# Memory keys and values of a decoder step from one 512-column product instead of two separate projections

## The chip, the cores and the metric

One Trainium2 chip, one of its cores. The metric is the device time of one execution in microseconds, median of the runs shown; engines are named as in the profile: PE (TensorE products), PEld (its weight loads), DVE (VectorE), ACT (ScalarE), POOL (GpSimd), SP (SyncE, which here only issues DMAs).

## The reference, cut to what matters

A two-layer decoder step for 256 prompt tokens and 8 x 4 sampled tokens. Each layer has a mixer (block attention, a gated linear recurrence, a short convolution), a cross attention into 256 memory tokens, and a gated MLP. The change concerns the memory keys and values, which are inputs of the cross attention and outputs of the step:

```python
D_MODEL = 1024; N_MEM = 256; XA_HEADS = 4; XA_HEAD_DIM = 64   # XA_WIDTH = 256
def memory_kv(mem, g, wk, wv):
    m = rmsnorm(mem, g)
    return ((m @ wk).reshape(B, N_MEM, XA_HEADS, XA_HEAD_DIM),
            (m @ wv).reshape(B, N_MEM, XA_HEADS, XA_HEAD_DIM))

def cross_attn(x, g, wq, wo, mk, mv):
    q = (rmsnorm(x, g) @ wq).reshape(B, T, XA_HEADS, XA_HEAD_DIM)
    s = jnp.einsum('bthd,bmhd->bhtm', q, mk) * XA_HEAD_DIM ** -0.5
    o = jnp.einsum('bhtm,bmhd->bthd', softmax(s), mv).reshape(B, T, XA_WIDTH)
    return o @ wo
```

## The kernel before, in words

Every engine walks the same list of steps (`layer_schedule`), written out by hand. A step marked "D" or "A" fills one of the eight PSUM banks on PE and is emptied by DVE or by ACT; "op" steps use no bank. PE fills the banks in the order of the list, round and round; DVE and ACT empty theirs strictly in the order of the list as well (`take` on ACT: wait for the fill, copy). So an engine that waits for one step holds back everything that stands behind it in its own list.

The steps at the end of the mixer, in their order, are: `cross`, **mk 0**, `ao` 3 (last attention output), `turn_ke`, `conv`, **mk 1**, `st` 0 (probabilities of the sampled tokens turned over on PE), `ho` 0 and 1 (recurrence outputs), `ss` 1 (scores of the second half of the sampled heads), `hn` 0 and 1 (per-head norm: PE sums squares, ACT guesses the root, DVE refines it), `so` 0 (sampled attention output), `st` 1, **mv 0**, six `split_mixed` (ACT rounds a piece of the mixed activations to fp32r, DVE forms the rest), **mv 1**, `round`/`rest` out 0 (the same split for the first weight piece of the output projection), `so` 1, two more `split_mixed`, `hstate`, and then `out` 0 to 7, the output projection. On ACT the two root guesses of `hn` stand ahead of the copies of `so` 0 and `st` 1:

```python
                elif step == "ssq" or step == "hn":
                    wait_emptied(act, l, step, *args)
                    guess()
```

`so` 1 on PE needs what ACT copied for `st` 1 (`probsT`):

```python
                elif step == "so":
                    p = args[0]
                    wait_emptied(pe, l, "st", p)
```

`mk` m computes 128 rows of the transposed keys `mkT` (weights stationary, the 256 memory tokens `mg` moving). `mv` t computes the values of 128 tokens (tokens stationary, two weight pieces of 128 columns moving, one after the other). `turn_mk`, after the output projection, turns `mkT` over into `mko`, the keys as they are stored. The weights come in pieces of 128 columns through four slots of `ring`; SP loads a piece when the step that used the slot before it is done (`piece_use`). One fp32 product in the code is two records in the trace.

Of the kernel before, what the change touches and what calls it, by code (L numbers as in the profile page):

```python
# [35 lines left out]
P = 128  # L36
# [3 lines left out]
N_MEM = 256  # L40
# [5 lines left out]
KT_D = D_MODEL // P  # L46
# [14 lines left out]
          + [("mk", (0,)), ("mk", (1,)), ("mv", (1,)), ("mv", (1,))]  # L61
          + [("out", (m,)) for m in range(8)] + [("xq", (0,)), ("xq", (1,))])
IN_PIECES = 2 * len(IN_CHUNKS)
P_MK, P_MV, P_OUT, P_XQ = IN_PIECES, IN_PIECES + 2, IN_PIECES + 4, IN_PIECES + 12
# [76 lines left out]
def layer_schedule(l):  # L141
# [5 lines left out]
    def a(who, step, *args):  # L147
        s.append((step, args, who))
# [115 lines left out]
    a("A", "mk", 0)  # L264
# [6 lines left out]
    a("A", "mk", 1)  # L271
# [9 lines left out]
    a("A", "mv", 0)  # L281
    for k in (6, 7, 4, 5, 0, 1):
        a("op", "split_mixed", k)
    a("A", "mv", 1)
# [131 lines left out]
def decoder_kernel(nc, a, out):  # L416
# [4 lines left out]
    with ExitStack() as ctx:  # L421
# [14 lines left out]
        ring = as_f32["ring"]  # L436
# [180 lines left out]
        def fill_no(l, step, *args):  # L617
            return banks.of[l, step, args] + 1
# [5 lines left out]
        def wait_emptied(eng, l, step, *args):  # L624

            who, count = banks.before[banks.of[l, step, args]]
            eng.wait_ge(emptied[who], count)

        def bank(l, step, *args):
            return ps[:, banks.of[l, step, args] % 8, :]  # L630
# [12 lines left out]
        def piece_use(l, p):  # L643

            kind, args = PIECES[p]
            return fill_no(l, kind, *args)
# [85 lines left out]
        def _(pool):  # L732
# [34 lines left out]
            for l, step, args, who in banks.steps:  # L767
# [36 lines left out]
                elif (step, args) == ("turn_mk", (1,)):  # L804
                    wait_emptied(pool, l, "turn_mk", 1)
                    store(mem_k_prompt[l, 0].rearrange("(t p) h d -> p t (h d)", p=P), mko)
                elif (step, args) == ("mv", (1,)):
                    wait_emptied(pool, l, "mv", 1)
# [121 lines left out]
        def _(act):  # L930
# [13 lines left out]
            def take(l, step, args, dst, src):  # L944
                act.wait_ge(filled, fill_no(l, step, *args))
                return nc.scalar.copy(dst, src)
# [22 lines left out]
            for l, step, args, who in banks.emptying_steps:  # L969
# [53 lines left out]
                elif step == "mk":  # L1023
                    take(l, step, args, mkT[:, args[0]], bank(l, step, *args)[:, 0:N_MEM]).then_inc(emptied["A"], 1)
                elif step == "mv":
                    if l and args[0] == 0:
                        act.wait_ge(stored, 16 * l * STORES_LAYER)
                    take(l, step, args, mv[:, args[0]], bank(l, step, *args)[:, 0:256]).then_inc(emptied["A"], 1)
                elif step == "turn_mk":
                    take(l, step, args, mko[:, args[0]], bank(l, step, *args)[:, 0:256]).then_inc(emptied["A"], 1)  # L1030
# [153 lines left out]
        def _(pe):  # L1184
# [10 lines left out]
            def whole(l, p):  # L1195

                pe.wait_ge(piece_in[p % 4], piece_count[l, p])
                return piece[p % 4].rearrange("p (k c) -> p k c", c=P)
# [31 lines left out]
            for l, step, args, who in banks.steps:  # L1230
# [77 lines left out]
                elif step == "mk":  # L1308
                    m = args[0]
                    w = whole(l, P_MK + m)  # L1310
                    for k in range(KT_D):
                        pe.wait_ge(s["mg_odd" if k % 2 else "mg_even"], KT_D // 2 * l + k // 2 + 1)
                        last = mm(o[:, 0:N_MEM], w[:, k], mg[:, k], start=k == 0, stop=k == KT_D - 1)  # L1313
                elif step == "mv":
                    t = args[0]
                    for c in (0, 1):
                        w = whole(l, P_MV + c)
                        for k in range(KT_D):
                            last = mm(o[:, P * c:P * c + P], mg[:, k, P * t:P * t + P], w[:, k], start=k == 0, stop=k == KT_D - 1)  # L1319
                elif step == "turn_mk":  # L1320
                    wait_emptied(pe, l, "mk", 1)
                    last = turn(o, mkT[:, :, P * args[0]:P * args[0] + P], P)
# [126 lines left out]
                elif step == "xs":  # L1449
                    h = args[0]  # L1450
                    wait_emptied(pe, l, "xq", 1)
                    r = slice(64 * (h % 2), 64 * (h % 2) + 64)
# [480 lines left out]
```

## Time and profile before

| what | value |
|---|---|
| median of 3 runs | 1012.09 us (1011.86 to 1013.77) |
| span of the profiled execution | 1012.0 us |
| PE busy | 932.8 us (92%) |
| PEld busy | 869.0 us (86%) |
| DVE, POOL, ACT busy | 680.2, 460.2, 435.5 us |
| mean granted PE clock | 0.950 of 2.4 GHz |

The profiled execution's span lies within 0.2 us of the fastest timed run and 0.1 us under the median, so its durations can be added to the median as they are. A row of the timeline gives the start, the time to the end of the last of the merged instructions, engine, line, operation, output and inputs, the form and the count; in brackets stands idle time ahead of it and what ended that. The granted clock 1.00 is 2.4 GHz and 0.50 is 1.2 GHz.

### The profile page before, as it was taken

What the parts mean: (1) busy time and instruction counts of PE and PEld (TensorE: products, weight loads), DVE (VectorE), ACT (ScalarE), POOL (GpSimd) and SP (SyncE); (2) the same over time, 40 slices, a digit from 0 to 9 for tenths busy, and PEclk for the clock granted to TensorE, in tenths of its full rate; (3) what the DMA queues carried; (4) which work ended last, traced back from release to release, by engine and by line L of the source; (5) the groups of instructions that cost most, each with busy time, mean ns of one, the idle gap of its engine ahead of it and who ended that gap; (6) DMA issues with size and microseconds to landing.
All of it is one profiled execution on the core that took longest, in us unless ns stands there. A gap on an engine that the chain in (4) does not pass through costs nothing.

```text
span 1012.0 us, 17881 instructions
## 1 busy us (share of the span) xinstructions
PE 932.8 (92%) x6566; PEld 869.0 (86%) x6566; DVE 680.2 (67%) x1260; ACT 435.5 (43%) x728; POOL 460.2 (45%) x701
## 2 busy tenths in 40 slices
PE   6889999998988889889989999999898899898996
PEld 4889988986788888889989998898588888888996
DVE  5567863654459999984455886276345999999533
ACT  4543541434545454444444254143355454453432
POOL 1412310422347777767651231043134777777651
PEclk9989997998689999999999999889868999999999
DMA  8745521566145454445557552139704454453442
GB/s 250 192 114 149 161 72 34 143 183 199 34 118 141 127 159 131 139 143 167 158 147 181 166 166 82 42 98 229 199 1 125 126 163 129 135 158 115 157 146 64
DMA packets 209409, 137.71 MB, mean 136 GB/s; under 512 B 23475, under 2 KB 202203, under 8 KB 209323
## 3 DMA queue, kind: packets, MB, share of 16 engines
q1 hardware_dynamic: 199904, 111.11, 39.2%
q0 software_dynamic: 8288, 22.85, 7.8%
q10 hardware_dynamic: 1131, 2.62, 0.7%
q8 instruction: 53, 0.87, 0.4%
q14 instruction: 33, 0.27, 0.1%
HBM read 131.11 MB, written 5.44 MB: 135 GB/s over the span
## 4 chain that ended last, share of the span: by engine, by line
PE 59%; POOL 16%; ACT 9%; issue 8%; DVE 4%; DMA 1%; POOLq 1%; DVEq 1%; ACTq 0%; SPq 0%
PE banks L1219 12%; PE banks L1220 11%; PE banks L1221 11%; POOL ring_r L875 10%; ACT keysT_r L1116 3%; ACT vals_r L1116 3%; POOL phase L909 3%; PE banks L1397 3%; PE banks L1479 2%; PE banks L1362 2%; PE banks L1319 2%; PE banks L1214 2%; POOL phase L902 1%; PE banks L1447 1%; PE banks L1313 1%
## 5 line engine op out<-in xcount | busy, mean ns | idle before, releaser
L1221 PE MATMUL banks<-mix_r,ring_r 128*128 128x288 f32 x1008 | 302.1, 300 | 0.0
L1894 DVE SCALAR_TENSOR_TENSOR phase<-phase,fpar 128x304 f32<-128x304 f32 x176 | 196.6, 1157 | 4.0 <-issue 0.4
L1221 PEld LDWEIGHTS banks<-mix_r,ring_r 128*128 128x128 f32 x1008 | 195.3, 194 | 0.0
L1219 PE MATMUL banks<-mix_r,ring_r 128*128 128x288 f32 x480 | 151.6, 316 | 9.0 <-issue 6.6
L875 POOL TENSOR_TENSOR ring_r<-ring,keysT_r 128x1024 fp32r<-128x1024 f32 (+2 forms) x36 | 98.9, 2746 | 52.2 <-ACT keysT_r L1116 48.4
L1220 PE MATMUL banks<-XG_r,keysT_r 128*128 128x288 f32 x384 | 115.3, 300 | 0.0
L1219 PEld LDWEIGHTS banks<-mix_r,ring_r 128*128 128x128 f32 x480 | 94.3, 196 | 15.4 <-issue 12.0
L1220 PE MATMUL banks<-XG_r,ring_r 128*128 128x288 f32 x352 | 107.0, 304 | 0.0
L1219 PE MATMUL banks<-mix_r,keysT_r 128*128 128x288 f32 x288 | 89.2, 310 | 18.3 <-POOL ring_r L875 17.0
L1116 ACT CAST ring_r<-ring 128x1024 fp32r<-128x1024 f32 x60 | 62.5, 1046 | 97.9 <-DMA ring<-in_w_in 71.6
L1221 PE MATMUL banks<-phase_r,ring_r 128*128 128x288 f32 x352 | 103.1, 293 | 0.0
L1220 PE MATMUL banks<-XG_r,vals_r 128*128 128x288 f32 x320 | 94.4, 295 | 0.0
L875 POOL TENSOR_TENSOR ring_r<-ring,vals_r 128x1024 fp32r<-128x1024 f32 (+2 forms) x32 | 84.5, 2641 | 12.5 <-ACT vals_r L1116 8.0
L1219 PE MATMUL banks<-mix_r,vals_r 128*128 128x288 f32 x240 | 72.2, 301 | 15.8 <-POOL ring_r L875 15.8
L1630 DVE TENSOR_TENSOR ring_r<-ring,ring_r 128x1024 fp32r<-128x1024 f32 x60 | 74.7, 1247 | 14.5 <-ACT ring_r L1116 14.1
L1162 ACT ACTIVATE phase<-phase 128x304 f32<-128x304 f32 x44 | 20.2, 460 | 136.0 <-DVE phase L1894 136.0
L1116 ACT CAST keysT_r<-ring 128x2048 fp32r<-128x2048 f32 (+1 forms) x36 | 66.8, 1861 | 22.1 <-DMA ring<-in_w_down 22.1
L1219 PEld LDWEIGHTS banks<-mix_r,keysT_r 128*128 128x128 f32 x288 | 55.5, 193 | 23.1 <-issue 21.1
L1630 DVE TENSOR_TENSOR ring_r<-ring,keysT_r 128x1024 fp32r<-128x1024 f32 (+1 forms) x36 | 43.7, 1213 | 47.0 <-ACT keysT_r L1116 47.0
L1220 PEld LDWEIGHTS banks<-XG_r,keysT_r 128*128 128x128 f32 x384 | 74.1, 193 | 0.2
L1220 PEld LDWEIGHTS banks<-XG_r,ring_r 128*128 128x128 f32 x352 | 69.3, 197 | 0.2
L909 POOL COPY phase<-phase 128x2 f32<-128x2 f32 x88 | 31.3, 356 | 83.1 <-DVE phase L1886 82.9
(298 smaller groups left out, 2311.7 us busy)
## 6 DMA issues: line engine op xcount, KB each, us to landing
ring<-in_w_up SPq DMA_DIRECT2D x88, 512.0 KB, 5.1
ring<-in_w_in SPq DMA_DIRECT2D x36, 512.0 KB, 3.9
ring<-in_w_down SPq DMA_DIRECT2D x16, 1024.0 KB, 5.2
ring<-in_w_down SPq DMA_DIRECT2D x8, 768.0 KB, 4.9
rawk<-in_cache_k POOLq DMA_DIRECT2D x32, 128.0 KB, 2.6
vals<-in_cache_v POOLq DMA_DIRECT2D x32, 128.0 KB, 2.4
ring<-in_w_in SPq DMA_DIRECT2D x16, 256.0 KB, 4.0
rawk<-in_cache_mem_k POOLq DMA_DIRECT2D x16, 256.0 KB, 4.7
```

Source lines behind the costliest of these rows:

```text
L875: g_.tensor_tensor(lo[:, cols], both[:, cols], hi_part[:, cols].bitcast(F32), ALU.subtract).then_inc(w_lo_pool, 1)
L909: g_.tensor_copy(ulast[:, j, g, 0:2], u[:, 256:258])
L1116: nc.scalar.copy(hi_part[:, 0:tiles * width], both[:, 0:tiles * width]).then_inc(w_hi, 1)
L1214: last = mm(out_[:, 0:N], w[:, k, cols], xg(l, stage, k), start=k == 0, stop=k == KT_D - 1)
L1219: mm(out_, hi_w, hi_x, start=start, stop=False)
L1220: mm(out_, hi_w, lo_x, start=False, stop=False)
L1221: return mm(out_, lo_w, hi_x, start=False, stop=stop)
L1319: last = mm(o[:, P * c:P * c + P], mg[:, k, P * t:P * t + P], w[:, k], start=k == 0, stop=k == KT_D - 1)
L1362: last = mm(o[:, 0:256], qs[:, P * b:P * b + P], keysT[:, p, b], start=b == 0, stop=b == 7)
L1397: last = mm(o[0:n, at:at + n // 2], hk[r, p, c], q, start=True, stop=True)
L1630: v.tensor_tensor(lo[:, cols], both[:, cols], hi_part[:, cols].bitcast(F32), ALU.subtract).then_inc(w_lo_dve, 1)
L1894: last = v.scalar_tensor_tensor(out=y[ab][:, 0:304], in0=uab[i % 2][ab][:, w:304 + w], scalar=fpar[:, 3 * l + w, c:c + 1], in1=y[ab][:, 0: ...
```

## The change

The steps `mk` 0, `mk` 1, `mv` 0 and `mv` 1 become two steps `mem` 0 and `mem` 1, which stand where `mk` 0 and `mk` 1 stood. `mem` t holds 128 memory tokens stationary and moves all four weight pieces past them as one operand of 512 columns; the bank holds values in its first half and keys in its second. ACT copies the halves to `mv` and `mko`. `turn_mk` now turns `mko` over into `mkT`, and the cross-attention scores (`xs`) wait for it. All four slots of `ring` are held until `mem` 1 is done. The stores of keys and values stand behind `mem` 1 on POOL, and so does the expansion `vexp`.

```diff
@@ layer_schedule @@
-    a("A", "mk", 0)
+    a("A", "mem", 0)
     a("op", "snorm", 0)
     a("A", "ao", 3)
...
-    a("A", "mk", 1)
+    a("A", "mem", 1)
     a("A", "st", 0)
...
     a("A", "so", 0)
     a("A", "st", 1)
-    a("A", "mv", 0)
     for k in (6, 7, 4, 5, 0, 1):
         a("op", "split_mixed", k)
-    a("A", "mv", 1)
     a("op", "round", "out", 0, l)
     a("op", "rest", "out", 0, l)
     a("A", "so", 1)
@@ piece_use @@
+            if kind in ("mk", "mv"):
+                return fill_no(l, "mem", 1)
@@ POOL @@
-                elif (step, args) == ("turn_mk", (1,)):
-                    wait_emptied(pool, l, "turn_mk", 1)
+                elif (step, args) == ("mem", (1,)):
+                    wait_emptied(pool, l, "mem", 1)
                     store(mem_k_prompt[l, 0].rearrange("(t p) h d -> p t (h d)", p=P), mko)
-                elif (step, args) == ("mv", (1,)):
-                    wait_emptied(pool, l, "mv", 1)
                     store(mem_v_prompt[l, 0].rearrange("(t p) h d -> p t (h d)", p=P), mv[:])
@@ ACT @@
-                elif step == "mk":
-                    take(l, step, args, mkT[:, args[0]], bank(l, step, *args)[:, 0:N_MEM]).then_inc(emptied["A"], 1)
-                elif step == "mv":
-                    if l and args[0] == 0:
+                elif step == "mem":
+                    t = args[0]
+                    if l and t == 0:
                         act.wait_ge(stored, 16 * l * STORES_LAYER)
-                    take(l, step, args, mv[:, args[0]], bank(l, step, *args)[:, 0:256]).then_inc(emptied["A"], 1)
+                    b_ = bank(l, step, t)
+                    take(l, step, args, mv[:, t], b_[:, 0:256])
+                    nc.scalar.copy(mko[:, t], b_[:, 256:512]).then_inc(emptied["A"], 1)
                 elif step == "turn_mk":
-                    take(l, step, args, mko[:, args[0]], bank(l, step, *args)[:, 0:256]).then_inc(emptied["A"], 1)
+                    t = args[0]
+                    take(l, step, args, mkT[:, :, P * t:P * t + P],
+                         bank(l, step, t)[:, 0:256].rearrange("p (k m) -> p k m", k=2)).then_inc(emptied["A"], 1)
@@ PE @@
-                elif step == "mk":
-                    m = args[0]
-                    w = whole(l, P_MK + m)
+                elif step == "mem":
+                    t = args[0]
+                    for p in range(P_MK, P_OUT):
+                        pe.wait_ge(piece_in[p % 4], piece_count[l, p])
+                    w = ring[:, 2:4].rearrange("p a (q k c) -> p k (a q) c", q=2, c=P)
                     for k in range(KT_D):
                         pe.wait_ge(s["mg_odd" if k % 2 else "mg_even"], KT_D // 2 * l + k // 2 + 1)
-                        last = mm(o[:, 0:N_MEM], w[:, k], mg[:, k], start=k == 0, stop=k == KT_D - 1)
-                elif step == "mv":
-                    t = args[0]
-                    for c in (0, 1):
-                        w = whole(l, P_MV + c)
-                        for k in range(KT_D):
-                            last = mm(o[:, P * c:P * c + P], mg[:, k, P * t:P * t + P], w[:, k], start=k == 0, stop=k == KT_D - 1)
+                        last = mm(o, mg[:, k, P * t:P * t + P], w[:, k], start=k == 0, stop=k == KT_D - 1)
                 elif step == "turn_mk":
-                    wait_emptied(pe, l, "mk", 1)
-                    last = turn(o, mkT[:, :, P * args[0]:P * args[0] + P], P)
+                    wait_emptied(pe, l, "mem", 1)
+                    for p in (0, 1):
+                        last = tr(o[:, P * p:P * p + P], mko[:, args[0], P * p:P * p + P], ident[:])
...
                 elif step == "xs":
                     h = args[0]
                     wait_emptied(pe, l, "xq", 1)
+                    wait_emptied(pe, l, "turn_mk", 1)
```

On PE, between `st` 1 and `so` 1 in the first layer, the order before is this (the line numbers are those of each kernel; L1366/L1367 is `st` 1, L1319 is `mv`, L1375 is `so` 1):

```order
L1366 MATMUL banks<-con,phase 128x128
L1367 MATMUL banks<-con,phase 32x128
L1319 MATMUL banks<-ring,XG 128x128 [waits piece0_in,emptied_by_act]
L1319 MATMUL banks<-ring,XG 128x128 x7
L1319 MATMUL banks<-ring,XG 128x128 [waits piece1_in]
L1319 MATMUL banks<-ring,XG 128x128 x7
L1319 MATMUL banks<-ring,XG 128x128 [waits piece0_in,emptied_by_dve]
L1319 MATMUL banks<-ring,XG 128x128 x7
L1319 MATMUL banks<-ring,XG 128x128 [waits piece1_in]
L1319 MATMUL banks<-ring,XG 128x128 x7
L1375 MATMUL banks<-phase,vals 128x16 [waits vals_in,emptied_by_act,emptied_by_dve]
```

The same place on PE after the change (L1364/L1365 is `st` 1, L1373 and L1375 are `so` 1, L1407 is `hstate`, L1220 begins `out` 0):

```order
L1364 MATMUL banks<-con,phase 128x128
L1365 MATMUL banks<-con,phase 32x128
L1373 MATMUL banks<-phase,vals 128x16 [waits vals_in,emptied_by_act]
L1373 MATMUL banks<-phase,vals 128x16 x15
L1375 MATMUL banks<-phase 128x128
L1407 MATMUL banks<-phase 64x64 [waits emptied_by_act,emptied_by_dve]
L1407 MATMUL banks<-phase 64x64 x7
L1220 MATMUL banks<-mix_r,ring_r 128x288 [waits mixed_lo,w_lo_dve,emptied_by_dve]
```

The 32 products of `mv` are gone from here, so `so` 1, with its wait for ACT, follows `st` 1 at once.

On ACT, at the same place, before (L950 are the two guesses of `hn`, L1072 the copies of `so`, L946 phase and L1064 those of `st` 1, L1082 the casts of `split_mixed`, L1116 `round` out 0):

```order
L950 ACTIVATE Rn<-vv 128x288 [waits emptied_by_dve] x2
L1072 COPY phase<-banks 64x2x32 [waits filled]
L1072 COPY phase<-banks 64x2x32
L946 COPY phase<-banks 128x256 [waits filled]
L1064 COPY phase<-banks 32x128
L946 COPY mv<-banks 128x256 [waits filled]
L1082 CAST mix_r<-phase 128x288 [waits conv_done] x2
L1082 CAST mix_r<-phase 128x288 [waits h_out] x2
L1082 CAST mix_r<-phase 128x288 x2
L946 COPY mv<-banks 128x256 [waits filled]
L1116 CAST ring_r<-ring 128x1024 [waits piece2_in]
L1072 COPY phase<-banks 64x2x32 [waits filled]
```

And after:

```order
L948 ACTIVATE Rn<-vv 128x288 [waits emptied_by_dve] x2
L1073 COPY phase<-banks 64x2x32 [waits filled]
L1073 COPY phase<-banks 64x2x32
L944 COPY phase<-banks 128x256 [waits filled]
L1065 COPY phase<-banks 32x128
L1083 CAST mix_r<-phase 128x288 [waits conv_done] x2
L1083 CAST mix_r<-phase 128x288 [waits h_out] x2
L1083 CAST mix_r<-phase 128x288 x2
L1117 CAST ring_r<-ring 128x1024 [waits piece2_in]
L1073 COPY phase<-banks 64x2x32 [waits filled]
```

The two copies of `mv` are gone; the guesses of `hn` still stand ahead of the copies of `st` 1.

## Rows read from the trace of the kernel before

**Rows 1.** The page, part 1: busy us, share of the span, instructions.
```profile
PE 932.8 (92%) x6566; PEld 869.0 (86%) x6566; DVE 680.2 (67%) x1260; ACT 435.5 (43%) x728; POOL 460.2 (45%) x701
```

**Rows 2.** The chain that ended last, 168 to 189 us: start, us, what.
```profile
174.22 8.35 PE banks L1319 x64
```

**Rows 3.** Timeline of PE, first layer, mk 1.
```profile
149.33 3.62 PE L1313 MATMUL banks<-XG,ring 128*128 128x256 f32 x16
```

**Rows 4.** Lines L1313, L1319, L1414: ns min/median/max of one, first and last start.
```profile
L1313 PE MATMUL banks<-XG,ring x64: 379/379/483, 143.9 to 637.5; 128*128 128x256 f32 x64
...
L1319 PE MATMUL banks<-ring,XG x128: 274/275/421, 174.0 to 667.2; 128*128 128x128 f32 x128
...
L1414 PE MATMUL banks<-XG,phase x16: 587/587/638, 213.7 to 699.9; 32*64 32x512 f32 x16
```

**Rows 5.** Timeline of PE, first layer, so 0 to out 0.
```profile
169.30 3.64 PE L1375 MATMUL banks<-phase,vals 128*128 128x16 f32 x32
...
174.01 8.56 PE L1319 MATMUL banks<-ring,XG 128*128 128x128 f32 x64
182.40 3.64 PE L1375 MATMUL banks<-phase,vals 128*128 128x16 f32 x32
...
186.39 0.85 PE L1409 MATMUL banks<-phase 128*64 128x64 f32 x16
187.17 0.61 PE L1219 MATMUL banks<-mix_r,ring_r 128*128 128x288 f32 x1
```

**Rows 6.** Timeline of PE, second layer, mv and so 1.
```profile
659.08 8.37 PE L1319 MATMUL banks<-ring,XG 128*128 128x128 f32 x64
667.29 3.64 PE L1375 MATMUL banks<-phase,vals 128*128 128x16 f32 x32
```

**Rows 7.** Timeline of ACT, first layer, hn 1 to round out 0.
```profile
176.47 0.45 ACT L950 ACTIVATE Rn<-vv 128x288 f32<-128x288 f32 x1 [3.66 <-DVE vv L1574]
...
177.52 0.25 ACT L1064 COPY phase<-banks 32x128 f32<-32x128 f32 x1
...
179.30 2.45 ACT L1082 CAST mix_r<-phase 128x288 fp32r<-128x288 f32 x6
...
182.87 1.05 ACT L1116 CAST ring_r<-ring 128x1024 fp32r<-128x1024 f32 x1
```

**Rows 8.** Timeline of ACT, second layer, end of st 1.
```profile
662.77 0.25 ACT L1064 COPY phase<-banks 32x128 f32<-32x128 f32 x1
```

**Rows 9.** Timeline of DVE, first layer, ss 1 to rest out 0.
```profile
168.53 0.42 DVE L1751 COPY phase<-banks 128x256 f32<-128x256 f32 x1 [4.60 <-PE banks L1362]
...
179.46 0.52 DVE L1840 SCALAR_TENSOR_TENSOR phase<-phase,par 128x288 f32<-128x288 f32 x1
...
183.95 1.23 DVE L1630 TENSOR_TENSOR ring_r<-ring,ring_r 128x1024 fp32r<-128x1024 f32 x1 [1.72 <-ACT ring_r L1116]
```

**Rows 10.** Stretches: us, busy (x) of PE, PEld, DVE, ACT, POOL, granted clock, DMA.
```profile
159.60:166.30 6.70, 6.70 (x33) 5.75 (x32) 0.91 (x2) 0.00 (x0) 0.00 (x0) 0.50 0.01 2
...
173.30:176.50 3.20, 3.20 (x16) 3.13 (x16) 2.66 (x7) 0.03 (x1) 0.00 (x0) 0.50 0.00 0
176.70:186.80 10.10, 10.10 (x100) 9.95 (x100) 6.14 (x13) 5.21 (x16) 1.16 (x2) 1.00 0.17 55
186.90:190.20 3.30, 3.30 (x19) 3.18 (x16) 2.74 (x3) 3.04 (x6) 3.30 (x4) 0.50 0.56 161
```

**Rows 11.** Timeline of PE, yo 1, wholly in a stretch of granted clock 0.50.
```profile
254.13 6.83 PE L1479 MATMUL banks<-phase,vals 128*128 128x8 f32 x32
```

**Rows 12.** Line L690 in 115 to 150 us: the weight pieces' DMAs, us to landing.
```profile
L690 SPq DMA_DIRECT2D ring<-in_w_mv x2: 368/368/368, 131.3 to 136.2; - x2
...
DMA to landing us min/median/max: 3.9/3.9/4.9
```

**Rows 13.** Timeline, first layer: ACT copies of turn_mk, first scores xs on PE.
```profile
228.70 0.89 ACT L946 COPY phase<-banks 128x256 f32<-128x256 f32 x3
...
231.85 2.08 PE L1454 MATMUL banks<-mkT,phase 64*128 64x256 f32 x8
```

More of the change, by code:

```diff
@@ L60 @@
 PIECES = ([("in", (part, m)) for part, _ in IN_CHUNKS for m in (0, 1)]
-          + [("mk", (0,)), ("mk", (1,)), ("mv", (1,)), ("mv", (1,))]
+          + [("mk", (0,)), ("mk", (1,)), ("mv", (0,)), ("mv", (1,))]
           + [("out", (m,)) for m in range(8)] + [("xq", (0,)), ("xq", (1,))])
```

## The prediction, made before the changed kernel had run

> **What bounds the kernel now.** I read the busy shares first. PE is busy 92% of the span [rows 1], so the question for any edit on PE is whether it takes work off PE or only moves it to where PE would otherwise have had nothing to do. Then I read the chain that ended last around the steps in question: from 168 to 189 us it lies on PE without a break, and its longest piece is the 64 records of `mv` [rows 2]. Then PE's own timeline there: `so` 0 from 169.30, `mv` 0 and 1 from 174.01, `so` 1 from 182.40, `hstate` from 186.39, `out` 0 from 187.17 [rows 5]; nothing ahead of these rows is marked as idle. Last I read ACT and DVE in the same stretch, which a chain on PE does not show. They run a slow serial chain from the end of `ss` 1: DVE starts at 168.53 and finishes the second norm at 179.46 + 0.52 = 179.98 [rows 9], and ACT's guess for that norm can only run at 176.47, after 3.66 us of waiting for DVE [rows 7]. ACT's copies of `so` 0 and `st` 1 stand behind that guess, and the last of them ends at 177.52 + 0.25 = 177.77 [rows 7]. PE had turned `st` 1 over by 174.01 and then did `mv` until 182.40. So `mv` covers a wait of PE: without it PE would have had to wait for ACT from 174.01 to 177.77, because `so` 1 needs that copy.
>
> **What the change costs and gives, layer by layer.**
>
> *The products.* A 256-column record lasts 379 ns, a 128-column one 275, a 512-column one 587 [rows 4]: 104 ns for each 128 columns more, so the width is paid in full and only the fixed part is shared. Sixteen 256-column records take 3.62 us with the tail of the last [rows 3]; less its part beyond the spacing, (3.62 - 0.38) / 15 = 0.216 us each and 3.46 us for the step. There are four such steps (two in each layer). A 512-column record is 208 ns longer, thus 0.216 + 0.208 to 2 x 0.216, and I take 0.43 us. One `mem` step is 16 of them, 6.87 us, and the two of a layer take 13.7 us where `mk` 0 and 1 took 6.9. Everything from `ao` 3 on is pushed back by **+6.8 us** in each layer. That includes DVE's and ACT's chain, since it begins with the end of `ss` 1 on PE.
>
> *What is taken out.* `mv` filled 182.40 - 174.01 = 8.39 us in the first layer [rows 5] and 667.29 - 659.08 = 8.21 us in the second [rows 6]: **-8.4 and -8.2 us**. That is longer than its columns would need at full clock, because its first records ran at granted clock 0.50, from 173.3 to 176.5 us [rows 10], and lasted 421 ns instead of 275 [rows 4].
>
> *The wait that comes out.* In times of before, PE now reaches `so` 1 at 174.01 and may start at 177.77 plus some 0.1 us for the signal: **+3.9 us**. In the second layer ACT ends its copy at 662.77 + 0.25 = 663.02 [rows 8] against 659.08: **+4.0 us**. Its bounds: zero, if ACT could copy earlier, which the order on ACT excludes, and the 3.9 us of the rows. I take the rows.
>
> *The clock behind the wait.* The granted clock went to 0.50 when PE had worked on narrow products (159.6 to 166.3, after `ho` with its 4-column products; 173.3 to 176.5, after the 16-column products of `so` 0; 186.9 to 190.2, after those of `so` 1), and came back when wide ones had run (`mv`, from 176.7) [rows 10]. After the change no wide product stands between `so` 0 and `out` 0, only a wait of almost 4 us and `so` 1. So I expect the clock to fall behind `so` 0 as before, and to stay at 1.2 GHz through the wait, `so` 1 and `hstate`. What `so` 1 then costs: 32 records with 128 x 128 weights and few columns took 6.83 us at clock 0.50 [rows 11] and 3.64 us at 1.00 [rows 5], a difference of 3.2; for `so` 1's last product and `hstate` I estimate 0.4 more from the 0.85 us of their row [rows 5]. Together **+3.5 us** in a layer. The lower bound is zero, if the clock came back at once.
>
> *`out` 0.* It began at clock 0.50 before (187.17, clock low to 190.2) and will again. How much of it falls into the slow stretch depends on where that stretch ends. I put **+0.3 and +0.5 us**, between nothing and the 1.4 us that slow running cost it before (about half of 3 us).
>
> Other conditions of `out` 0 do not bind. Without `mv`, ACT goes from 177.77 to the casts; the fourth waits for DVE's 179.98, and the last ends about 181.2 (six take 2.45 us, 0.41 each [rows 7]); `round` out 0 takes 1.05 [rows 7], `rest` 1.23 [rows 9]: about 183.6 in times of before, while PE gets there at 177.9 + 6.7 + 1.6 = 186.2. At full clock PE would be there at 182.6 and would wait 1.0 us for it.
>
> *What costs nothing, and why.* `mem` 0 needs all four weight pieces. The last is issued at 136.2 and lands within 4.9 us [rows 12], by 141.1; PE reaches the step at 143.9 [rows 4], so 2.8 us remain. The pieces of `out` 0 and 1 are now loaded behind `mem` 1, but ACT rounds the first of them far later (before, `mk` 1 ended at 152.95 [rows 3] and the rounding began at 182.87 [rows 7]); those of `out` 2 and 3 come earlier than before, which nobody waits for, because PE ran `out` without a gap. `xs` now needs ACT's copy of `turn_mk`; the three copies that include it end at 228.70 + 0.89 = 229.59, `xs` starts at 231.85 [rows 13], so 2.3 us cover it. ACT's number of copies is the same. The stores and `vexp` on POOL move forward into a time in which POOL had nothing to do.
>
> *Sum.* First layer: 6.8 - 8.4 + 3.9 + 3.5 + 0.3 = +6.1. Second: 6.8 - 8.2 + 4.0 + 3.5 + 0.5 = +6.6. Together +12.7 us. Nothing behind the mixer absorbs it, since the output projection and the MLP take their input from there and their weights are loaded as slots come free. 1012.1 + 12.7 gives **1025 us**.
>
> **The rivals.**
>
> 1. *The wait comes, the clock does not stay low.* `so` 1 runs at full speed, and PE then waits for the split of `out` 0. First layer 6.8 - 8.4 + 3.9 + 1.0 = +3.3, second +3.6, together +6.9: **1019 us**. For it: the clock follows PE's recent work, and where its steps fall against the program isn't fixed by the program. Against it: 16-column products alone brought the clock down twice in the rows.
>
> 2. *The wide product is cheaper than its columns* (the side of faster). The place is the 32 records of `mem` in a layer. If one came every 0.18 us instead of 0.43, `mem` would shrink by 8 us, and with the wait and the slow clock as in the sum the layer would change by 6.1 - 8 = -1.9 and 6.6 - 8 = -1.4 us: **1009 us**. It decides in favour of faster from about 0.23 us per record, where 32 x 0.2 balances the 6.3 us lost. Against it stand the three widths [rows 4], which lie on one line. The Trainium skill (TensorE: Matmul & The Clock Gate, Back-to-back issue gap) speaks for it: in a stream of weight loads and products it gives about 81 ns per product for 128 columns and about 131 ns for 512, so that a fourfold width costs 1.6 times as much. Scaled by that, 0.112 us from one narrow record of `mv` to the next (an estimate: 0.216 less 0.104) would become the 0.18 us above. The rows of this fp32 kernel don't show it, and I give it little.
>
> 3. *PE does not wait*, because ACT's copies come earlier than I read. Then the sum has only the products: 6.8 - 8.4 and 6.8 - 8.2, together -3.0, thus **1009 us** again. Only the removed weight loads and the removed slow start of `mv` would be seen. Against it: the guess of `hn` 1 stands ahead on ACT and waits for DVE [rows 7], and both move with PE.
>
> 4. *It gets worse than the sum*: the slow clock reaches through `out` 0 into `out` 1, or `mem` waits for its weights after all. Each stretch of low clock as long as the last [rows 10] costs about 1.7 us; two more and some waiting give **1031 us** or above.
>
> **How the numbers follow.** My forecast (wait and low clock, 1021 to 1029 by itself) gets 0.68, rival 1 gets 0.16, rival 2 gets 0.04, rival 3 gets 0.04, rival 4 gets 0.08. The range reaches from rival 1's lower end, 1016, to 1030, where rival 4 begins, and leaves out 0.16. A change under 0.2% (2 us) is about what a measurement of this kernel can't tell from none. Rivals 2 and 3 lie at -0.3%, close to that border, and between them and rival 1 there is little: faster 0.06, same 0.04, slower 0.90.
>
> **What would show it.** PE's timeline should have `mem` as 16 records in about 7 us, each lasting about 587 ns at full clock; behind the six records of `st` 1 a gap of 3 to 4 us that ends with ACT's copy of `st` 1 (line 1065 of the changed kernel), in both layers; `so` 1 at clock 0.50 with 6 to 7 us for its 32 records; `out` 0 about 6 us later against the start of `mem` 0 than against that of `mk` 0. DVE's chain from `ss` 1 to the second norm should take the same 11.5 us. If the gap is there and `so` 1 takes 3.6 us, rival 1 holds; if `mem` takes 3 us, rival 2; if there is no gap, rival 3. The forecast is wrong if something that stood behind `mv` on PE had been waited for later anyway, so that delays merge, or if the slow stretches elsewhere in the program fall differently because everything after the first layer is shifted.

## The result, and the profile of the changed kernel

The changed kernel takes 1027.15 us (median of 4 runs, 1025.45 to 1028.71) against 1012.93 us of the kernel before (4 runs, 1011.86 to 1014.60): ratio 1.0138, 95% interval 1.0110 to 1.0165. It is slower, by 14.2 us, and the range given held it. The profiled spans, 1024.7 and 1012.0 us, differ by 12.7 us.

The page, part 1: PE works 5.7 us more than before [rows 1] on 128 records fewer.

```profile
PE 938.5 (92%) x6438; PEld 861.0 (84%) x6438; DVE 675.7 (66%) x1260; ACT 435.0 (42%) x728; POOL 459.3 (45%) x701
```

The one wait of PE that has no counterpart before: in all, how often, and the longest (us).

```profile
PE banks L1373 <- ACT phase L1065: 7.8, 2, 4.3
```

Line L1316, the new wide product: ns min/median/max of one, first and last start.

```profile
L1316 PE MATMUL banks<-ring,XG x64: 592/592/697, 143.5 to 651.2; 128*128 128x512 f32 x64
```

PE's timeline, first layer and then (from 635.88) the second: `mem` 0, `mem` 1, `so` 0, the last record of `st` 1, `so` 1, `hstate`, the first record of `out` 0, and the first step behind `out` 0.

```profile
143.51 7.13 PE L1316 MATMUL banks<-ring,XG 128*128 128x512 f32 x16
...
152.36 7.03 PE L1316 MATMUL banks<-ring,XG 128*128 128x512 f32 x16
...
175.74 3.64 PE L1373 MATMUL banks<-phase,vals 128*128 128x16 f32 x32
...
180.39 0.42 PE L1365 MATMUL banks<-con,phase 128*32 128x128 f32 x1
184.30 6.98 PE L1373 MATMUL banks<-phase,vals 128*128 128x16 f32 x32 [3.49 <-ACT phase L1065]
...
191.93 1.18 PE L1407 MATMUL banks<-phase 128*64 128x64 f32 x16
193.04 0.61 PE L1220 MATMUL banks<-mix_r,ring_r 128*128 128x288 f32 x1
...
197.90 0.60 PE L1327 MATMUL banks<-con,rawk 128*128 128x128 f32 x4
...
635.88 7.13 PE L1316 MATMUL banks<-ring,XG 128*128 128x512 f32 x16
...
666.65 3.64 PE L1373 MATMUL banks<-phase,vals 128*128 128x16 f32 x32
...
675.57 6.98 PE L1373 MATMUL banks<-phase,vals 128*128 128x16 f32 x32 [4.34 <-ACT phase L1065]
...
684.30 0.61 PE L1220 MATMUL banks<-mix_r,ring_r 128*128 128x288 f32 x1
...
689.27 0.60 PE L1327 MATMUL banks<-con,rawk 128*128 128x128 f32 x4
```

The reader is to see the gap in brackets ahead of `so` 1, and behind it the same 32 records that took 3.64 us before [rows 5, 6], now 6.98 us. What PE waits for is on ACT and DVE. ACT's timeline, the guess of `hn` 1 and the copy of `st` 1:

```profile
182.90 0.44 ACT L948 ACTIVATE Rn<-vv 128x288 f32<-128x288 f32 x1 [3.65 <-DVE vv L1573]
...
183.95 0.25 ACT L1065 COPY phase<-banks 32x128 f32<-32x128 f32 x1
```

DVE's timeline, the start and the end of the two norms: from 174.97 to 185.90 + 0.52 = 186.42 it takes 11.45 us, to the hundredth what it took before [rows 9]. The chain has only moved with PE. The last two rows are the split of the first weight piece of `out`, in the first and the second layer, which `out` 0 needs: it ends at 190.10 and 681.37 us, 2.9 us ahead of `out` 0 in both.

```profile
174.97 0.42 DVE L1750 COPY phase<-banks 128x256 f32<-128x256 f32 x1 [4.44 <-PE banks L1360]
...
185.90 0.52 DVE L1839 SCALAR_TENSOR_TENSOR phase<-phase,par 128x288 f32<-128x288 f32 x1
...
188.88 1.22 DVE L1629 TENSOR_TENSOR ring_r<-ring,ring_r 128x1024 fp32r<-128x1024 f32 x1 [0.25 <-ACT ring_r L1117]
...
680.14 1.23 DVE L1629 TENSOR_TENSOR ring_r<-ring,ring_r 128x1024 fp32r<-128x1024 f32 x1 [0.25 <-ACT ring_r L1117]
```

Stretches of the changed kernel (columns as in [rows 10]): from behind `so` 0 into `out` 0 in the first layer, the four recurrence outputs `ho` of the second layer, and from `st` 1 into `out` 0 of the second layer.

```profile
179.50:196.50 17.00, 13.51 (x69) 12.45 (x69) 11.14 (x23) 7.94 (x19) 1.48 (x3) 0.50 0.01 3
...
651.60:660.40 8.80, 8.80 (x102) 7.67 (x100) 1.00 (x3) 1.05 (x4) 4.08 (x5) 1.00 0.62 187
...
670.50:686.90 16.40, 12.06 (x66) 11.26 (x66) 11.31 (x23) 7.92 (x20) 0.61 (x1) 0.52 0.00 0
```

In the first layer the clock is at 1.2 GHz for 17 us on end where before it was low for 3.2 and 3.3 us with 10.1 us of full speed between [rows 10].

**The ledger.** For the second layer of the kernel before, the rows shown so far give only `mv` and `so` 1. Its PE timeline has the first step behind `out` 0 in the first layer, then `mk` 0, `so` 0, the first record of `out` 0 and the first step behind it in the second:

```profile
191.83 0.60 PE L1329 MATMUL banks<-con,rawk 128*128 128x128 f32 x4
...
628.83 3.72 PE L1313 MATMUL banks<-XG,ring 128*128 128x256 f32 x16
...
654.19 3.64 PE L1375 MATMUL banks<-phase,vals 128*128 128x16 f32 x32
...
672.18 0.61 PE L1219 MATMUL banks<-mix_r,ring_r 128*128 128x288 f32 x1
...
676.71 0.60 PE L1329 MATMUL banks<-con,rawk 128*128 128x128 f32 x4
```

With these and [rows 4 to 6] each part of a layer is a difference of two starts, after less before, in us:

| part of a layer | layer 1 | predicted | layer 2 | predicted |
|---|---|---|---|---|
| first memory step to `so` 0 | 32.23 - 25.40 = +6.83 | +6.8 | 30.77 - 25.36 = +5.41 | +6.8 |
| `so` 0 to `so` 1 (`mv` out, wait in) | 8.56 - 13.10 = -4.54 | -4.5 | 8.92 - 13.10 = -4.18 | -4.2 |
| `so` 1 to `out` 0 (clock) | 8.74 - 4.77 = +3.97 | +3.5 | 8.73 - 4.89 = +3.84 | +3.5 |
| `out` 0 to the step behind it | 4.86 - 4.66 = +0.20 | +0.3 | 4.97 - 4.53 = +0.44 | +0.5 |
| sum | 54.39 - 47.93 = +6.46 | +6.1 | 53.39 - 47.88 = +5.51 | +6.6 |

Ahead of the first layer's steps the changed kernel is 0.39 us early (143.51 against 143.90), between the layers it loses 0.98 (635.88 - 197.90 = 437.98 against 628.83 - 191.83 = 437.00), behind them 0.14. The five add up to 12.7.

### The profile page after: what moved, and what is told of

It reads as the page before. It is cut to its first block, busy times and chain, and to the rows that moved or that the text cites. A ratio compares the mean times of both kernels' runs of the same rounds, so it can differ in the third digit from the quotient of the medians.

```text
span 1024.7 us, 17629 instructions
## 1 busy us (share of the span) xinstructions
PE 938.5 (92%) x6438; PEld 861.0 (84%) x6438; DVE 675.7 (66%) x1260; ACT 435.0 (42%) x728; POOL 459.3 (45%) x701
## 4 chain that ended last, share of the span: by engine, by line
PE 58%; POOL 15%; ACT 9%; issue 9%; DVE 5%; DMA 1%; DVEq 1%; POOLq 1%; ACTq 0%; SPq 0%
PE banks L1220 12%; PE banks L1221 11%; PE banks L1222 11%; POOL ring_r L873 10%; ACT vals_r L1117 3%; ACT keysT_r L1117 3%; PE banks L1316 3%; POOL phase L907 3%; PE banks L1395 2%; PE banks L1478 2%; PE banks L1360 2%; PE banks L1215 2%; POOL phase L900 1%; PE banks L1373 1%; PE banks L1445 1%
## 5 line engine op out<-in xcount | busy, mean ns | idle before, releaser
L1220 PE MATMUL banks<-mix_r,ring_r 128*128 128x288 f32 x480 | 153.1, 319 | 9.0 <-issue 6.5
L1220 PEld LDWEIGHTS banks<-mix_r,ring_r 128*128 128x128 f32 x480 | 95.8, 200 | 15.4 <-issue 11.8
L1220 PE MATMUL banks<-mix_r,keysT_r 128*128 128x288 f32 x288 | 88.9, 309 | 17.9 <-POOL ring_r L873 17.0
L1220 PE MATMUL banks<-mix_r,vals_r 128*128 128x288 f32 x240 | 72.2, 301 | 15.8 <-POOL ring_r L873 15.8
L1220 PEld LDWEIGHTS banks<-mix_r,keysT_r 128*128 128x128 f32 x288 | 55.3, 192 | 22.7 <-issue 21.2
```

The lines of the kernel that those rows point to most:

```text
L1220: mm(out_, hi_w, hi_x, start=start, stop=False)
```

## The experiments

The theory is the prediction's: in its old place `mv` covered the wait for ACT's copy and brought the clock back ahead of `so` 1; in the new place the same work does neither. Its rivals are that the 512-column shape costs the time, that the order on ACT alone does, and that the clock has no part in it. For each kernel the table gives the layers and the stretch between them, by the same two rows as above (first memory step, first step behind `out` 0). The stretch between holds the same products in all of them (2900 or 2901 records). Each ratio is against runs of the kernel before on the same chip, whose medians were 1013.55 us (position to copy_first), 1013.83 (mem1_late, keep_up, mv_between) and 1013.67 (the last two).

| kernel | median, us | ratio to before | layer 1 | layer 2 | between |
|---|---|---|---|---|---|
| before | 1012.93 | | 47.93 | 47.88 | 437.00 |
| changed | 1027.15 | 1.0138 (1.0110 to 1.0165) | 54.39 | 53.39 | 437.98 |
| position | 1028.32 | 1.0136 (1.0119 to 1.0153) | 54.70 | 53.53 | 438.04 |
| width | 1014.72 | 1.0004 (0.9994 to 1.0014) | 47.71 | 46.37 | 437.49 |
| filler | 1024.13 | 1.0110 (1.0082 to 1.0138) | 51.79 | 50.69 | 436.80 |
| copy_first | 1026.58 | 1.0126 (1.0110 to 1.0142) | 54.25 | 52.98 | 438.29 |
| mem1_late | 1023.22 | 1.0091 (1.0077 to 1.0106) | 53.95 | 53.10 | 434.80 |
| keep_up | 1025.83 | 1.0112 (1.0094 to 1.0131) | 52.17 | 53.62 | 439.87 |
| mv_between | 1013.35 | 0.9983 (0.9964 to 1.0003) | 45.08 | 48.65 | 440.55 |
| mv_between_again | 1012.47 | 0.9990 (0.9977 to 1.0003) | 45.09 | 48.68 | 437.28 |
| mv_ahead_ss | 1016.14 | 1.0013 (0.9998 to 1.0029) | 47.99 | 47.09 | 440.79 |

### position: the place alone, old shapes

```diff
     a("A", "mk", 0)
+    a("A", "mv", 0)
...
     a("A", "mk", 1)
+    a("A", "mv", 1)
...
-    a("A", "mv", 0)
...
-    a("A", "mv", 1)
```

> The kernel before, with mv 0 moved up to stand behind mk 0 and mv 1 behind mk 1: the four steps keep their shapes (weights stationary and 256 columns for mk, 128 columns for mv), only the place of mv changes. Theory (mv covered a wait of PE for ACT's copies of st 1, and kept the clock up): about the time of the changed kernel, 12 to 14 us over before (1025 to 1027), with a wait of 3.5 to 4.5 us ahead of so 1 in both layers. Rival (the 512-column shape is what costs): within 2 us of before.

It took 1028.32 us (1025.13 to 1028.46, 4 runs), a little above the 1025 to 1027 of the theory. The wait and both `so` 1 on PE's timeline are those of the changed kernel:

```profile
186.13 6.98 PE L1375 MATMUL banks<-phase,vals 128*128 128x16 f32 x32 [3.50 <-ACT phase L1064]
...
677.76 6.98 PE L1375 MATMUL banks<-phase,vals 128*128 128x16 f32 x32 [4.04 <-ACT phase L1064]
```

All of the loss is there with `mk` and `mv` still products of 256 and 128 columns. The loss does not need the wide shape.

### width: the shape alone, old place

```diff
-                        w = whole(l, P_MV + c)
-                        for k in range(KT_D):
-                            last = mm(o[:, P * c:P * c + P], mg[:, k, P * t:P * t + P], w[:, k], start=k == 0, stop=k == KT_D - 1)
+                        whole(l, P_MV + c)
+                    w = ring[:, 2].rearrange("p (q k c) -> p k q c", q=2, c=P)
+                    for k in range(KT_D):
+                        last = mm(o[:, 0:256], mg[:, k, P * t:P * t + P], w[:, k], start=k == 0, stop=k == KT_D - 1)
```

> The kernel before, with mv taking its two weight pieces as one operand of 256 columns, at the same place. Theory (a product costs its columns): 64 records at about 0.112 us become 32 at 0.216 in a layer, 0.2 to 0.3 us less, 0.5 us in all, so no difference that shows (1012.4). Rival (wide operands are much cheaper per column, by a third or more): 2 us less in a layer, 1009 or below.

`mv` as one operand of 256 columns took 1014.72 us (11 runs), not to be told from before. Its row on PE's timeline, the first layer, against 8.56 us for 64 records before [rows 5]:

```profile
174.14 8.19 PE L1320 MATMUL banks<-ring,XG 128*128 128x256 f32 x32
```

Half the records save 0.37 us here, but in the second layer they take 8.76 us against 8.37 for the 64 [rows 6], and the clock is low in a part of each of these steps. No saving from the width shows. The second layer is 1.5 us shorter as a whole, but 1.4 of that lies ahead of `so` 0 (23.95 us from the first memory step, against 25.36), where the work is that of the kernel before.

### filler: throwaway wide products in the gap

```diff
+                    if p:
+                        for _ in range(2):
+                            mm(o, ident, con[:, 0:512], start=True, stop=True)
```

These stand in `so`, ahead of its wait for the copy of `st` 1, and their result is overwritten.

> The changed kernel, with two products of 512 columns (constants only, the result is overwritten by so 1) put on PE ahead of the wait of so 1: four records, about 3.4 us at 1.2 GHz, so just the wait filled with work that nobody needs. Theory (the low clock behind the wait costs some 3.5 us in a layer): so 1 falls from 6.98 us to 3.6 to 4.5, PE then waits up to 1 us for the split of out 0, and the whole is 4 to 7 us faster than the changed kernel (1020 to 1023). Rival (so 1 is slow for another reason, or the clock comes back on its own): no gain, or up to 1 us slower than the changed kernel.

It took 1024.13 us, but its six runs are two groups: 1019.07, 1020.11 and 1021.65 at a mean granted clock of 0.947 to 0.950, and 1026.62, 1027.49 and 1028.32 at 0.943 to 0.944. The profile belongs to 1020.11. PE's timeline, both layers:

```profile
181.12 2.97 PE L1370 MATMUL banks<-con 128*128 128x512 f32 x4
184.71 5.22 PE L1376 MATMUL banks<-phase,vals 128*128 128x16 f32 x32 [0.63 <-ACT phase L1065]
...
667.75 3.38 PE L1370 MATMUL banks<-con 128*128 128x512 f32 x4
672.25 4.70 PE L1376 MATMUL banks<-phase,vals 128*128 128x16 f32 x32 [1.12 <-ACT phase L1065]
```

PE still cannot start `so` 1 before the copy, so nothing of the wait itself is won; but the clock is back at the start of `so` 1 and falls again within it (5.22 and 4.70 us instead of 6.98, where 3.6 to 4.5 were expected), and the layers are 2.60 and 2.70 us shorter than in the changed kernel. That much is the clock's, in the run in which it comes back. What remains over before in this profile, 3.86 + 2.81 = 6.7 us, is close to the 6.9 us that the prediction's first rival gave for a wait without the low clock. In the three slower runs next to nothing is won; they have no profile. The median lies 1 us above the range of the theory.

### copy_first: ACT's copy ahead of the norms

```diff
-    a("D", "hn", 0)
-    a("D", "hn", 1)
     a("A", "so", 0)
     a("A", "st", 1)
+    a("D", "hn", 0)
+    a("D", "hn", 1)
```

> The changed kernel, with so 0 and st 1 moved ahead of hn 0 and hn 1 on all engines, so that ACT's copies of st 1 no longer stand behind the root guesses. Theory (what PE lacks is work to cover DVE's serial chain from ss 1 to the second norm, so a wait taken away at so 1 comes back ahead of out 0): the wait ahead of so 1 vanishes, so 1 still runs at the low clock, a new wait of 2 to 3 us stands ahead of out 0, and the whole gains 2 to 4 us over the changed kernel (1023 to 1025). Rival (the order on ACT alone is the cause): the whole wait of 7.8 us in two layers is gained, 1019 or below.

The wait ahead of `so` 1 is gone, and hardly any time with it: 1026.58 us, where 1023 to 1025 were expected. What PE waits for now, and PE's timeline with `so` 1 and the first record of `out` 0 in the first layer and `so` 1 in the second:

```profile
PE banks L1220 <- DVE ring_r L1629: 10.5, 2, 7.0
```

```profile
182.46 6.84 PE L1373 MATMUL banks<-phase,vals 128*128 128x16 f32 x32
...
194.62 0.58 PE L1220 MATMUL banks<-mix_r,ring_r 128*128 128x288 f32 x1 [3.49 <-DVE ring_r L1629]
...
673.20 3.65 PE L1373 MATMUL banks<-phase,vals 128*128 128x16 f32 x32
```

DVE's timeline, the start and the end of the two norms in the first layer:

```profile
176.97 0.42 DVE L1750 COPY phase<-banks 128x256 f32<-128x256 f32 x1 [4.71 <-PE banks L1360]
...
190.31 0.52 DVE L1839 SCALAR_TENSOR_TENSOR phase<-phase,par 128x288 f32<-128x288 f32 x1
```

PE meets DVE's serial chain one step later, ahead of `out` 0, for 3.5 and 7.0 us. In the second layer `so` 1 even ran at full clock, and what that gave went into the longer wait: a faster clock is worth nothing where PE then waits for the split. But the edit did more than change the order on ACT: the sums of squares of the norms now stand behind `so` 0 and `st` 1 on PE too, and the chain takes 190.31 + 0.52 - 176.97 = 13.86 us, 2.41 more than in the changed kernel. Without that, some 1.1 of the 3.5 us would be left in the first layer (an estimate, 3.49 - 2.41). So the run shows that most of the wait comes back ahead of `out` 0 in this kernel; how much an earlier copy on ACT alone would give is not shown.

### mem1_late: the second wide step at mv's old place

```diff
-    a("A", "mem", 1)
...
     a("A", "st", 1)
+    a("A", "mem", 1)
```

> The changed kernel, with mem 1 moved to where mv stood before (on PE between st 1 and so 1, on ACT behind the six casts). Theory (what was lost is the cover, not the shape): the wait ahead of so 1 vanishes and so 1 runs at full clock again (3.6 us); but the four weight slots are now held until mem 1 ends, so the first pieces of out land 4 to 5 us behind it and out 0 waits 2 to 4 us for them in each layer: 4 to 8 us over before, 6 to 10 us faster than the changed kernel (1017 to 1021). Rival (the 512-column shape or the four-piece operand costs by itself): no gain over the changed kernel (1026 to 1028).

It took 1023.22 us, where 1017 to 1021 were expected. PE's timeline, first layer: `mem` 1, `so` 1 and `out` 0.

```profile
174.91 8.45 PE L1316 MATMUL banks<-ring,XG 128*128 128x512 f32 x16
183.20 3.64 PE L1373 MATMUL banks<-phase,vals 128*128 128x16 f32 x32
...
193.45 0.58 PE L1220 MATMUL banks<-mix_r,ring_r 128*128 128x288 f32 x1 [5.54 <-issue]
```

ACT's timeline names what `out` 0 waits for, which PE's row leaves at "issue":

```profile
190.16 1.04 ACT L1117 CAST ring_r<-ring 128x1024 fp32r<-128x1024 f32 x1 [6.12 <-DMA ring<-in_w_out]
```

The cover is back: no wait ahead of `so` 1, and `so` 1 at full clock in both layers. But the wide step needs all four weight pieces until its end (174.91 + 8.45 = 183.36), only then can the first piece of `out` be loaded into a slot, and `out` 0 waits 5.54 us for it (4.38 in the second layer; 2 to 4 were expected). The layers are 0.44 and 0.29 us shorter than in the changed kernel, so one price takes the place of the other. The profiled span is 4.2 us below the changed kernel's (1020.5 against 1024.7), and most of that lies outside the layers: 3.18 us between them, where the products are the same and the mean granted clock is 0.97 instead of 0.96. Why the clock fares better there stays open.

### keep_up: throwaway products inside so as well

```diff
+                    if p:
+                        for _ in range(2):
+                            mm(o, ident, con[:, 0:512], start=True, stop=True)
...
+                        if b in (2, 5):
+                            mm(o[:, P:512], ident, con[:, 0:384], start=True, stop=True, skip_group_check=True)
```

The products inside `so` go to unused columns of the PSUM bank in which `so` is still being summed, and change the sampled attention output.

> The changed kernel with throwaway products of constants that nobody reads: two of 384 columns inside each so (after its second and its fifth pair of sequences) and two of 512 columns ahead of the wait of so 1. They add some 1.3 us to each so, but should keep the clock at 2.4 GHz through the wait, so 1, hstate and out 0. Theory (low clock there costs 3.3 us in so 1, some 0.8 in what follows and up to 1.4 in out 0, in each layer): the wait shrinks by what so 0 grew, so 1 takes about 5 us instead of 6.98, and all runs are 5 to 9 us faster than the changed kernel (1018 to 1022), spreading less than with the filler alone. Rival (the clock is a side show): slower than the changed kernel by the 2 to 3 us that the extra products take on so 1.

It took 1025.83 us, not the gain that was expected. In the first layer the clock still fell behind `so` 0, but it was back ahead of `so` 1, and the layer is 2.22 us shorter than in the changed kernel; in the second it fell in the middle of `so` 1 and the layer is 0.23 us longer. PE's timeline, twelve records in `so` 1 of the first layer and then the second layer (L1378 is `so`, L1376 the throwaway work):

```profile
187.97 1.41 PE L1378 MATMUL banks<-phase,vals 128*128 128x16 f32 x12
...
676.10 0.89 PE L1376 MATMUL banks<-con 128*128 128x384 f32 x2
...
678.47 1.63 PE L1376 MATMUL banks<-con 128*128 128x384 f32 x2
679.89 2.58 PE L1378 MATMUL banks<-phase,vals 128*128 128x16 f32 x12
```

Twelve records of `so` cost 1.41 us at full clock and 2.58 at low, and the same throwaway product 0.89 and 1.63. Throwaway work did not hold the clock up in both layers, and in the second it cost what it saved.

### mv_between and mv_between_again: half of mv among the recurrence outputs

```diff
     a("D", "ho", 0)
+    a("A", "mv", 0)
     a("D", "ho", 1)
...
-    a("A", "mv", 0)
```

> The kernel before, with mv 0 moved between ho 0 and ho 1; mv 1 alone stays between st 1 and so 1. Theory (PE lacks wide work at two places: some 4 us behind st 1 for the wait, and between the narrow products of ho, so 0 and so 1 for the clock): mv 1, 3.6 to 5 us, still covers the wait, and mv 0 keeps the clock at 2.4 GHz through ho 1 and ss 1, where before it was low for 6.7 us and cost about 3 us; 3 to 6 us faster than before (1008 to 1011). Rival (only the total of PE's work counts): no difference, within 1 us of before. If one mv is too little to cover the wait, 2 to 4 us slower.

> The same kernel as mv_between, run once more to settle whether it is faster than before. Theory that the place of half of mv between the narrow products of ho brings a part of the low clock back: the median is 2 to 4 us under that of before, with runs spread over 8 us or more, and the interval of the ratio excludes 1. Rival, that the steps of the clock only fall elsewhere: the median is within 1 us of that of before.

This starts from the kernel before, with the other half of `mv` still ahead of `so` 1. The medians are 1013.35 us (1005.78 to 1017.38, 12 runs) and 1012.47 us (1008.46 to 1014.96, 12 runs); both intervals hold 1, so it is not told from no change, and the gains that were expected (3 to 6 us, then 2 to 4) did not come. PE's timeline of the first of the two, first layer (scores `ss` 1, `mv` 1, `so` 1) and the second layer's `ss` 1:

```profile
165.20 3.70 PE L1362 MATMUL banks<-keysT,phase 128*128 128x256 f32 x16
...
175.13 5.85 PE L1319 MATMUL banks<-ring,XG 128*128 128x128 f32 x32
180.82 3.64 PE L1375 MATMUL banks<-phase,vals 128*128 128x16 f32 x32
...
651.03 5.16 PE L1362 MATMUL banks<-keysT,phase 128*128 128x256 f32 x16
```

Half of `mv` is enough to cover the wait for the copy. The wide step among narrow ones keeps the clock up through `ho` and `ss` 1 in the first layer but not in the second, and in the second PE now waits 0.8 us ahead of `out` 0. The layers are alike in both profiles, 2.85 and 2.84 us shorter in the first, 0.77 and 0.80 longer in the second; the stretch between them, with the same work, took 440.55 and 437.28 us. So 2 us are won at this place, and what the stretch between them loses can be more than that: in the first profile its products take 3.0 us longer than in the kernel before (PE busy 411.08 against 408.10 us).

### mv_ahead_ss: the same half behind both recurrence outputs

```diff
     a("D", "ho", 1)
+    a("A", "mv", 0)
...
-    a("A", "mv", 0)
```

> The kernel before, with mv 0 moved to right behind both ho steps, ahead of ss 1; mv 1 stays between st 1 and so 1 (shapes and work unchanged). Theory: mv 1 alone covers the wait for the copy of st 1 (about 4 us), so no wait appears ahead of so 1. The low clock that ss 1 had in before (5.2 instead of 3.7 us for its sixteen records) now falls on mv 0, which takes about as much longer, so the time is that of before within 2 us (1012 to 1015). Rival, that wide products bring the clock back whatever they follow and it then stays: ss 1 and so 0 run at full clock, mv 0 takes 4 us, and the time is 1009 to 1011.

It took 1016.14 us (1008.81 to 1018.13, 12 runs), 1.1 us above the range of the theory, and its interval just holds 1. PE's timeline, first layer: `mv` 0, `ss` 1, `mv` 1, `so` 1.

```profile
162.74 5.29 PE L1319 MATMUL banks<-ring,XG 128*128 128x128 f32 x32
168.01 3.70 PE L1362 MATMUL banks<-keysT,phase 128*128 128x256 f32 x16
...
177.50 4.68 PE L1319 MATMUL banks<-ring,XG 128*128 128x128 f32 x32
182.02 3.64 PE L1375 MATMUL banks<-phase,vals 128*128 128x16 f32 x32
```

There is no wait ahead of `so` 1. The slow running has moved from `ss` 1 (3.70 us, 5.23 before) to `mv` 0 (5.29 us, where 3.84 was seen in the run before this one): once the clock is low, whatever comes next pays. The layers sum to 0.7 us less than before, so the loss in the median is not in them; in this profile 3.79 us are lost between the layers, 1.2 of them in waits of PE for the DMA of the cached memory keys, which the kernel before does not have there.

No kernel was found that beats the kernel before by more than its runs scatter.

## Why the prediction was right, step by step

*The products.* Right in the first layer: +6.83 us. A record of `mem` comes every (7.03 - 0.59) / 15 = 0.43 us, the price worked out from the three widths of [rows 4]. The rival of a cheap wide product is refuted by this row. The Trainium skill (TensorE: Matmul & The Clock Gate, Back-to-back issue gap) gives two figures whose ratio would make it 0.18 us (an estimate); the trace of this fp32 kernel does not agree.

*`mv` out, the wait in.* Right: -4.54 and -4.18 us where -4.5 and -4.2 follow from the terms, with 3.49 and 4.34 us of idle PE in front of `so` 1, ended by ACT's copy. The rival of no wait is refuted, and the position run shows that moving the work, without any change of shape, is sufficient for it. The mem1_late run shows the converse, that wide work put back there removes the wait ahead of `so` 1.

*The clock.* Right in kind, a little small in size: +3.97 and +3.84 us against +3.5. `so` 1 took 6.98 us where 6.83 had been read off another step, and the last product of `so` 1 and `hstate` also lost somewhat more. That the low clock is a cost of its own, and not another name for the wait, is shown by the filler profile, where 5.3 us of the two layers come back while PE may not start `so` 1 any earlier. But it is no cost that could be won back whole: the split for `out` 0 ends only 2.9 us ahead of `out` 0, so a full clock in the changed kernel could give at most 2.9 us in a layer before PE waits there, and in the second layer of copy_first it gave nothing. The rival "wait without low clock" is wrong for the change as made, but its 6.9 us are close to what a slightly different kernel, filler, showed in its profiled run.

*`out` 0.* +0.20 and +0.44 against +0.3 and +0.5. The split of its first weight piece did not bind, as said. In copy_first, where `so` 1 comes earlier and the split later, it does. That PE would wait 1.0 us for it at full clock is not shown: no run had the wait ahead of `so` 1 and then all of `so` 1 at full clock without added work.

*What was to cost nothing.* Right: no row of the waits names the weights of `mem`, `turn_mk` or `xs`.

*Where the sum was lucky.* The 12.7 us of the sum meet the 12.7 us of the spans partly by luck, because things cancel that it did not have. In the second layer the clock fell earlier before than after: the four recurrence outputs ran at a mean of 0.81 there, and at 1.00 in the changed kernel (the stretch 651.60 to 660.40 above), which makes the products' term 5.41 instead of 6.83 us. Against that, 0.98 us were lost between the layers, and the clock term is 0.8 us larger in the two layers together. The row of the kernel before, from its `st` 0 into `ss` 1:

```profile
637.70:648.30 10.60, 10.60 (x102) 9.26 (x101) 1.21 (x3) 0.85 (x3) 0.00 (x0) 0.81 0.18 52
```

The prediction had named this as a way to go wrong, that slow stretches elsewhere fall differently.

*One statement that was wrong.* The section on the time before took the profiled span for a run's own time. A run's time is 1.6 to 1.7 us above its span (2.2 in one run of width): the changed kernel's profiled run took 1026.33 us with a span of 1024.7. The span of 1012.0 us therefore belongs to a run near 1013.7 us, and a difference worked out from its durations was added to a base 1.6 us lower. The difference between the kernels is not touched, but the predicted time is: from the time of that run it would have been 1026.4 us.

What stays open is how the 14 us of the medians divide into wait and clock in a run without a profile. In the filler profile, where the clock came back for a part of `so` 1, 5.3 of the 12.0 us that the change cost in the two layers were gone.

## What to carry to other kernels

Before moving work on the busiest engine, look for what the work stands beside: 8 us of wide products were worth far more next to the serial chain of two other engines than among work that is wide anyway. A wide step that follows narrow ones also pays for bringing the clock back, so that taking it out makes the next narrow step pay. And a wider operand holds all its weight slots until its last record, which puts off the loads behind it; that price appears only when the step stands late.

## What the runs showed of the hardware that was not expected

*Runs of one kernel scatter with the same work, in the main with the clock.* The filler kernel's runs fall into 1019 to 1022 us (mean granted clock 0.947 to 0.950) and 1026 to 1028 (0.943 to 0.944). Those of mv_between reach from 1005.78 (0.963) to 1017.38 us; there the clock is not all of it, for the slowest run had 0.955 and one of 1013.69 us 0.953. The stretch between the layers, 437 us with the same products, took 434.80 to 440.79 us in eleven profiles. A gain of 2 us in one place, as in mv_between, drowns in this, and comparing one place in the trace tells more than the medians.

*Narrow products need the clock as much as wide ones.* Records of 16 columns with 128 x 128 weights took 3.64 us per 32 at 2.4 GHz and 6.98 at 1.2, nearly the factor of two, so their time is hardly a fixed part.

*A product that starts a sum can disturb another sum in other columns of its PSUM bank.* In keep_up the throwaway products started sums in columns 128 to 511 while `so` was being summed in columns 0 to 127, and the sampled attention output came out changed. The Trainium skill (PSUM — Partial Sum Buffer, The four PSUM rules) says that such a product clears the written marks over the whole bank, so that the next products overwrite instead of adding; the changed output agrees with it, but no run here tests it further.
